# Expert scores of the gathered tokens: fetched as rows of 128 floats and picked out on VectorE

## The edit

The gelu values are stored as three rows of 128 floats per expert (tokens of block 0, tokens of block 1, and the last 128 of the 288, of which the last 32 are the sample tokens), with two stores for each one of before. A gather fetches for each token the whole row of its expert, 512 bytes instead of 4. Four gathers make a lot, there are two lot buffers, and GpSimd issues a lot after every fourth row gather, two lots ahead of its use. For each lot VectorE multiplies with the identity (or a mask of 32 columns), sums along the row, and multiplies with the route weights. The lot buffers take the room of four of the eight gelu buffers of the dense pass and of the second output buffer YT; so the turns of the gathered output are placed differently between the chunks.

```diff
-    GB = [AR[:, C_OH + TD * i:C_OH + TD * (i + 1)] for i in range(8)]
+    GB = [AR[:, C_OH + TD * i:C_OH + TD * (i + 1)] for i in range(4)]
+    mask4 = AR[:, C_DOT + TG + TSA:C_DOT + TG + 2 * TSA]
+    EB = [AR[:, C_OH + 1024 + 512 * i:C_OH + 1024 + 512 * (i + 1)].rearrange("p (k t) -> p k t", k=4) for i in range(2)]
...
-    gelus = nc.dram_tensor("gelu_rows", [NK * NK * TG, 1], F32, kind="Internal").ap()
-    gstore = gelus.rearrange("(k i j t) o -> k j i (t o)", i=4, j=NK, t=TG)
+    gelus = nc.dram_tensor("gelu_rows", [NK * NK * 3, P], F32, kind="Internal").ap()
+    gstore = gelus.rearrange("(k i j b) t -> k j i (b t)", i=4, j=NK, b=3)
...
-    YT = {0: AR[:, C_OH:C_OH + DM], 1: AR[:, C_OH + DM:C_OH + 2 * DM], 4: AR[:, C_OH:C_OH + DM]}
+    YT = AR[:, C_OH:C_OH + DM]
...
-    ag_st = [Sig(f"gelu_rows_stored{b}", 16 * 16) for b in range(2)]
-    el_ld = [Sig(f"picked_gelu_loaded{c}", 16 * TSA) for c in range(NROW // TSA)]
-    a_v = Sig("expert_act_ready", NK, 8)
+    ag_st = [Sig(f"gelu_rows_stored{b}", 16 * 32) for b in range(2)]
+    el_ld = [Sig(f"picked_gelu_loaded{c}", 16 * NROW // 2) for c in range(2)]
+    el_us = Sig("picked_gelu_used", NROW // 4)
+    a_v = Sig("expert_act_ready", NK, 4)
...
             with g.Fori(0, 16) as k:
                 for b in range(2):
                     g.wait_ge(sg_s.sem, sg_s.at(l, k * 2 + (b + 1)))
-                    g.dma_start(gstore[k * 2 + b], SG[b]).then_inc(ag_st[b].sem, 16)
+                    g.dma_start(gstore[k * 2 + b][:, :, 0:2 * P], SG[b][:, :, 0:2 * P]).then_inc(ag_st[b].sem, 16)
+                    g.dma_start(gstore[k * 2 + b][:, :, 2 * P:3 * P], SG[b][:, :, TG - P:TG]).then_inc(ag_st[b].sem, 16)
             for b in range(2):
-                g.wait_ge(ag_st[b].sem, ag_st[b].at(l, 16 * 16))
+                g.wait_ge(ag_st[b].sem, ag_st[b].at(l, 16 * 32))
                 g.nop(nofuse=True)
             g.wait_ge(ex_r.sem, ex_r.at(l, 1))
             g.nop(nofuse=True)
 
-            def picked_gelu(n):
-                blk, k = gathered(n)
-                g.indirect_dma_start(DOT[:, GCOL[blk] + k:GCOL[blk] + k + 1], None, gelus,
-                                     bass.IndirectOffsetOnAxis(ap=EIX[blk][:, k:k + 1].bitcast(U32), axis=0)).then_inc(el_ld[n // TSA].sem, 16)
-
-            for n in range(2 * TSA):
-                picked_gelu(n)
+            def picked_gelus(lot):
+                if lot >= 2:
+                    g.wait_ge(el_us.sem, el_us.at(l, lot - 1))
+                    g.nop(nofuse=True)
+                for j in range(4):
+                    blk, k = gathered(4 * lot + j)
+                    g.indirect_dma_start(EB[lot % 2][:, j, :], None, gelus,
+                                         bass.IndirectOffsetOnAxis(ap=EIX[blk][:, k:k + 1].bitcast(U32), axis=0)).then_inc(el_ld[lot % 2].sem, 16)
+
+            picked_gelus(0)
+            picked_gelus(1)
             g.wait_ge(vn_ld.sem, vn_ld.at(l, 16 * NK))
             g.nop(nofuse=True)
             for n in range(NROW):
-                if n + 2 * TSA < NROW:
-                    picked_gelu(n + 2 * TSA)
                 blk, k = gathered(n)
                 if n >= 4:
                     g.wait_ge(row_us.sem, row_us.at(l, n - 3))
                     g.nop(nofuse=True)
                 g.indirect_dma_start(ROW[n % 4], None, vrows,
                                      bass.IndirectOffsetOnAxis(ap=IDX[:, GCOL[blk] + k:GCOL[blk] + k + 1], axis=0)).then_inc(row_ld[n % 4].sem, 16)
+                if n % 4 == 3 and n // 4 + 2 < NROW // 4:
+                    picked_gelus(n // 4 + 2)
...
             with pe.Fori(0, 3) as d:
                 for b in range(2):
                     out_chunk(d, b)
+            turned(0, 0)
             out_chunk(3, 0)
-            turned(0, 0)
             turned(1, 1)
             out_chunk(3, 1)
             turned(2, 4)
...
-                    if n % TSA == 0:
-                        cols = slice(GCOL[blk] + k, GCOL[blk] + k + TSA)
-                        v.wait_ge(el_ld[n // TSA].sem, el_ld[n // TSA].at(l, 16 * TSA))
+                    if n % 4 == 0:
+                        cols, b = slice(GCOL[blk] + k, GCOL[blk] + k + 4), n // 4 % 2
+                        x0, own = (0, ident[:, :]) if blk < NT else (P - TSA, mask4)
+                        v.wait_ge(el_ld[b].sem, el_ld[b].at(l, 64 * (n // 8 + 1)))
                         v.nop(nofuse=True)
+                        picks = EB[b][:, :, x0:P]
+                        tt(picks, picks, bc(own.unsqueeze(1), [P, 4, P - x0]), ALU.mult)
+                        v.drain()
+                        NV.tensor_reduce(DOT[:, cols], picks, AX.X, ALU.add)
+                        v.drain()
                         tt(DOT[:, cols], DOT[:, cols], GW[:, cols], ALU.mult)
-                        v.drain()
+                        v.drain().then_inc(el_us.sem, 1)
...
+            v.wait_ge(oh_mm.sem, oh_mm.at(l, 64))
+            v.nop(nofuse=True)
+            ts(mask4, iota[:, 0:TSA], pcol[:, 1:2], None, ALU.is_equal)
             for n, blk in enumerate((0, 1, 4)):
                 cp(EIX[blk], IDX[:, GCOL[blk]:GCOL[blk] + (P if blk < NT else TSA)])
                 v.drain()
-                ts(EIX[blk].bitcast(U32), EIX[blk], float(TG), pcol[:, n:n + 1], ALU.mult, ALU.add)
+                ts(EIX[blk].bitcast(U32), EIX[blk], 3.0, float(n), ALU.mult, ALU.add)
...
-                tt(WB[:, i_, :], WB[:, i_, :], GB[i_ % 8], ALU.mult).then_inc(a_v.sem, 1)
+                tt(WB[:, i_, :], WB[:, i_, :], GB[i_ % 4], ALU.mult).then_inc(a_v.sem, 1)
...
-                        s_.wait_ge(a_v.sem, a_v.at(l, k * 8 + (b * 4 + j + 1 - 8)))
-                        act(GB[b * 4 + j], PS[:, 2 + j % 2, 0:TD], ACT.Gelu_apprx_tanh).then_inc(gl_s.sem, 1)
+                        s_.wait_ge(a_v.sem, a_v.at(l, k * 8 + (b * 4 + j + 1 - 4)))
+                        act(GB[j], PS[:, 2 + j % 2, 0:TD], ACT.Gelu_apprx_tanh).then_inc(gl_s.sem, 1)
...
-                copy(YT[blk], htk(blk)).then_inc(ya_s.sem, 1)
+                copy(YT, htk(blk)).then_inc(ya_s.sem, 1)
 
             s_.wait_ge(a_v.sem, a_v.at(l, NK))
             gathered_copy(1, 0)
+            s_.wait_ge(yt_mm.sem, yt_mm.at(l, 1))
             gathered_copy(2, 1)
-            s_.wait_ge(yt_mm.sem, yt_mm.at(l, 1))
+            s_.wait_ge(yt_mm.sem, yt_mm.at(l, 2))
             gathered_copy(3, 4)
```

More of the change, by code:

```diff
@@ L183, in build @@
     epsc = sb("epsc", [P, 3])
-    pcol = sb("pcol", [P, 3])
+    pcol = sb("pcol", [P, 2])
     rs8 = sb("rs8", [P, 2, HB])
@@ L1120, in turned @@
                 for c in range(DC):
-                    src = YT[blk][:, c * P:(c + 1) * P]
+                    src = YT[:, c * P:(c + 1) * P]
                     if blk < NT:
@@ L1155, in _ @@
         cp(W[1][:, 0:1].bitcast(U32), pcol[:, 0:1])
-        ts(pcol[:, 1:2], pcol[:, 0:1], float(P), None, ALU.add)
         v.drain()
@@ L1159, in _ @@
         v.drain()
-        cp(pcol[:, 2:3], W[1][:, 0:1].bitcast(U32))
-        v.drain()
-        ts(pcol[:, 2:3], pcol[:, 2:3], float(2 * P), None, ALU.add)
+        cp(pcol[:, 1:2], W[1][:, 0:1].bitcast(U32))
         v.drain()
@@ L1965, in staged @@
                 if j == 0:
-                    s_.wait_ge(ag_st[b].sem, ag_st[b].at(l, k * 16))
+                    s_.wait_ge(ag_st[b].sem, ag_st[b].at(l, k * 32))
                 s_.wait_ge(ring_used[j], tiles_used(l, k * 2 + (G_W + b)))
```

## The computation

```python
def run(xb):                                   # a block of tokens
    q = (xb @ w_q).reshape(blk, PEER_HEADS, 2, PEER_QDIM // 2)
    s = jnp.einsum("thpd,pnd->thpn", q, keys)
    sv, si = lax.top_k(s, PEER_TOPK)
    cand = sv[:, :, 0, :, None] + sv[:, :, 1, None, :]
    cidx = si[:, :, 0, :, None] * N_KEYS + si[:, :, 1, None, :]
    best, pos = lax.top_k(cand.reshape(blk, PEER_HEADS, 256), PEER_TOPK)
    eidx = jnp.take_along_axis(cidx.reshape(blk, PEER_HEADS, 256), pos, axis=-1)
    g = jax.nn.softmax(best, axis=-1)
    act = jax.nn.gelu(jnp.einsum("thkd,td->thk", u_tab[eidx], xb))
    return jnp.einsum("thk,thkd->td", g * act, v_tab[eidx])
```

## Baseline

| | before |
|---|---|
| time, median of 3 runs | 6508.61 us (6508.3 to 6511.84) |
| profiled execution, time and span | 6506.17 us, 6504.6 us |
| TensorE (PE) busy | 6079.0 us, 93% of the span |
| VectorE (DVE) busy | 2341.5 us, 36% |
| ScalarE (ACT) busy | 806.1 us, 12% |
| GpSimd (POOL) busy | 1319.2 us, 20% |
| chain that ended last | PE 90%, DVE 4%, DMA 2%, DVE queue 2% |
| DMA | 1168.83 MB, mean 180 GB/s |
| DMA issues of expert v rows | 2 x 288, of 128 rows each |
| stores of gelu values | 64, 576.0 KB each, 4.0 us to landing |

### One profiled run, no edit

How to read it: one execution, slowest core, us unless ns; L and a number is a source line. 1 busy time by engine, 2 the same in 40 slices (tenths; PEclk the granted TensorE clock), 3 DMA queues, 4 the chain that set the end, 5 groups by cost and what they waited for, 6 DMA issues and landing times.

```text
span 6504.6 us, 82022 instructions
## 1 busy us (share of the span) xinstructions
PE 6079.0 (93%) x27548; PEld 4726.5 (73%) x27548; DVE 2341.5 (36%) x5128; ACT 806.1 (12%) x1476; POOL 1319.2 (20%) x1553
## 2 busy tenths in 40 slices
PE   6998887999899999999979978879999999999998
PEld 3886675527778888888848856755377788888887
DVE  1114232212195325554401142322122943255543
ACT  1101111101112321100011011111011123111000
POOL 0000000120000047775200000011100000477752
PEclk9998895599999999999999988955999999999999
DMA  6882111063144449999769721120531443499996
GB/s 231 259 245 73 44 41 61 16 189 109 52 161 160 142 149 349 343 348 344 291 217 267 229 70 42 40 72 18 176 109 55 172 159 139 169 348 342 350 348 257
DMA packets 642537, 1168.83 MB, mean 180 GB/s; under 512 B 61073, under 2 KB 402065, under 8 KB 641249
## 3 DMA queue, kind: packets, MB, share of 16 engines
q1 hardware_dynamic: 510080, 760.84, 35.2%
q0 software_dynamic: 132192, 404.84, 17.4%
HBM read 1097.87 MB, written 201.82 MB: 200 GB/s over the span
## 4 chain that ended last, share of the span: by engine, by line
PE 90%; DVE 4%; DMA 2%; DVEq 2%; issue 1%; ACT 1%; SPq 0%; ACTq 0%; POOL 0%; POOLq 0%
PE PS L1081 29%; PE PS L1114 14%; PE PS L549 12%; PE PS L625 4%; PE PS L1036 3%; PE PS L743 2%; PE PS L984 2%; PE PS L1057 2%; PE PS L1055 2%; PE PS L1100 2%; PE PS L1017 2%; DMA ring<-in_wst 1%; PE PS L595 1%; PE PS L581 1%; PE PS L921 1%
## 5 line engine op out<-in xcount | busy, mean ns | idle before, releaser
L1081 PE MATMUL PS<-hT,ring 128*128 128x288 f32 (+1 forms) x8192 | 1902.8, 393 | 5.1 <-ACT arena L1787 5.1
L1081 PEld LDWEIGHTS PS<-hT,ring 128*128 128x128 f32 x8192 | 1548.5, 190 | 313.8 <-issue 5.5
L1114 PE MATMUL PS<-arena,ring 128*128 128x256 f32 x4096 | 884.9, 379 | 3.3 <-DVE arena L1743 3.3
L1114 PEld LDWEIGHTS PS<-arena,ring 128*128 128x128 f32 x4096 | 777.9, 190 | 109.7 <-issue 4.1
L1787 ACT ACTIVATE arena<-PS 128x512 f32<-128x512 f32 (+9 forms) x538 | 333.1, 629 | 2751.8 <-DVEq L1775 661.0
L549 PE MATMUL PS<-hT,ring 128*128 128x272 f32 x2816 | 658.1, 393 | 0.0
L549 PEld LDWEIGHTS PS<-hT,ring 128*128 128x128 f32 x2816 | 529.5, 190 | 105.8 <-issue 0.9
L514 POOL DMA_INDIRECT arena<-gelu_rows,hT x512 | 493.3, 963 | 164.5 <-issue 138.4
L625 PE MATMUL PS<-hT,ring 128*128 128x272 f32 x1536 | 414.3, 420 | 35.6 <-ACT arena L1787 35.6
L1634 DVE SCALAR_TENSOR_TENSOR PS<-arena,PS 128x1024 f32<-128x1024 f32 x282 | 363.0, 1287 | 230.0 <-DMA arena<-v_rows,RO 219.9
L1634 DVE SCALAR_TENSOR_TENSOR PS<-hT,arena,PS 128x1024 f32<-128x1024 f32 x288 | 370.5, 1286 | 165.3 <-DMA hT<-v_rows,RO 158.2
(11 more groups left out here) (360 smaller groups left out, 5810.1 us busy)
## 6 DMA issues: line engine op xcount, KB each, us to landing
ring<-in_uv SPq DMA_DIRECT2D x768, 512.0 KB, 5.3
ring<-in_wst SPq DMA_DIRECT2D x312, 512.0 KB, 3.7
v_rows<-in_uv SPq DMA_DIRECT2D x256, 512.0 KB, 6.4
gelu_rows<-arena POOLq DMA_DIRECT2D x64, 576.0 KB, 4.0
arena<-in_ck SPq DMA_DIRECT2D x128, 256.0 KB, 3.5
arena<-in_cvv POOLq DMA_DIRECT2D x128, 256.0 KB, 3.2
gate_tiles<-arena SPq DMA_DIRECT2D x96, 136.0 KB, 1.8
arena<-gate_tiles SPq DMA_DIRECT2D x48, 272.0 KB, 4.1
```

The lines of the kernel that those rows point to most:

```text
L1081: i = mm(PS[:, 2 + s % 2, 0:n], ring[:, s, c, :], src[:, c, :], start=(c == 0), stop=(c == DC - 1))
L1114: i = mm(PS[:, 2 + b, 0:TD], ring[:, s, j, :], WB[:, row, :], start=(row == 0), stop=(row == NK - 1))
```

## A guess before measuring

TensorE was taken to set the time, with the extra gather and VectorE work hidden. Twice the 1.06 us turn plus a little contention, 2 to 3 us in all, gave 6511 us, range 6503 to 6530.

## Measured

New time over old: 1.0035, so close to no change.

The changed kernel takes 6532.01 us (median of 9 runs, 6519.81 to 6536.14) against 6508.08 us for the kernel before: ratio 1.0035, 95% interval 1.0025 to 1.0045, slower by about 23 us. The forecast was 6511 us with a range of 6503 to 6530.

A forecast was written before the change was run, and what follows sets the result against it.

The forecast's parts named there:

- TensorE is not relieved by anything in the change: TensorE's chain, from first dense expert score to last output product, sets the time; the change removes nothing there.
- The price of the lot on VectorE: VectorE per four rows: 0.8 us product, 0.6 sum, 0.3 drains, 1.7 us a lot, 122 us a layer.
- It is tight but fits, so the extra work stays hidden.: Row loop: GpSimd's 10.2 us and VectorE's 6.8 us fit in the schedule's 11.05 us for four rows.
- Much of the lot's work falls into waits for row transfers.: VectorE in the row loop: much of the 1.7 us lot fills time it already spends waiting for row transfers.
- The four score buffers instead of eight: Dense scores: four buffers still give VectorE 13.8 us of lag.
- The first turn out of the shadow: First turn of eight transposes no longer runs in the shadow of a wait: 1.06 us, twice.
- The strongest way to slower: Gather bursts and heavier packets stretch each lot to 11.5 us, about 6546 us; slower by over 0.2% had chance 0.23.

## Looking back

### Why the prediction was wrong

**The main cause.** GpSimd issued the gelu gathers in bursts of four, 5.0 us during which it handed out no row gather, while VectorE's product and sum (a lot, about 1.7 us for every four rows) were added to the same loop of four row buffers. Either alone cost little, with intervals that hold 1 or begin at 1.0002: with the same work and the same traffic but one gather after each row gather (and one lot ahead instead of two) the kernel took 6509.11 us, 1.0008 of the kernel before; without VectorE's product and sum but with the bursts 6503.6 us, 1.0012; the kernel before with bursts alone 6500.38 us, 1.0000. Together they gave 1.0035 (1.0025 to 1.0045), and 1.0051 with each burst moved to a place where GpSimd never waits for a lot. With both, but only 4 bytes fetched per token, it was 1.0020 (1.0011 to 1.0030). VectorE's time to spare from 2480 to 3190 us (its waits for ScalarE and TensorE) tells the same: 169.6 us before, 127.2 with bursts alone, 79.1 with the work and traffic alone, 25.4 (62.7 in layer 1) with the bursts and traffic alone, 2.8 in the changed kernel. Once it was used up, the rows fell behind, and TensorE waited at the first product (6.2 and 6.6 us against 1.64) and before the last chunk (3.7 and 6.3 us against 0.97 before and 1.84 with the gathers one by one).

**TensorE is not relieved by anything in the change.** Right: its busy time was 6079.0 us before and 6090.3 after, and no experiment ended ahead of the kernel before by more than its interval.

**The price of the lot on VectorE, estimated at 1.7 us.** Right for the work itself, a little low for the engine: from the product's start at 2655.21 us to the end of the small product at 2656.89 us it is 1.68 us (0.68 + 0.69 + 0.16 and gaps), and the next row accumulation starts 0.41 us later. The Trainium skill gives (N + 151)/0.96 ns for a float32 tensor_tensor add of N elements (VectorE: DVE Perf Modes, "The TRN2 errata"), so 691 ns for 512; the product here has a median of 684.

**"It is tight but fits, so the extra work stays hidden."** This is the step that failed. The prediction compared sums: 10.2 us of GpSimd and 6.8 us of VectorE in the 11.05 us that the schedule gives to four rows. Both sums were about right (eight gathers in a row took 10.2 us, from 2662.74 to 2672.97 us). But each row buffer goes round a loop, GpSimd's issue, then the transfer (7.3 us), then VectorE, and what one engine does out of turn is added to the loop, even where each engine has time over. With each burst moved two row gathers later, one burst held the gather into a free buffer back by 4.4 us (2925.22 to 2929.65 us), and VectorE then stood idle for 5.40 us. A burst of 5.0 us and a lot of 1.7 us can't both hide behind four buffers. The sums hold for gathers issued one by one, where the same GpSimd work gave 1.0008. One reading behind the step was also too generous: of the 194.8 us that VectorE waited for ScalarE, 73.0 us lie before 2435 us, where no row is accumulated yet.

**"Much of the lot's work falls into waits for row transfers."** Wrong with bursts: VectorE's waits for rows grew, from 157.7 to 240.9 us (2480 to 3190 us), instead of shrinking. With gathers one by one it held beside the products only (2794 to 3190 us), where the waits for rows fell from 145.4 to 102.7 us and the spare time only from 50.9 to 32.5. Beside the dense scores (2480 to 2794 us) the waits for rows rose from 12.4 to 33.8 us, and the spare time fell from 118.7 to 46.6.

**The four score buffers instead of eight.** TensorE's waits don't lie at score tiles but at the end of the pass, where the last tile has to be finished whatever the number of buffers; and with four of them and gathers one by one the pass took 443.84 us, as before (443.83). Harmless, as forecast.

**The first turn out of the shadow, 1.06 us a layer.** Right: 0.87 us a layer, from the first product to the last chunk (390.65 against 389.78 us).

**The strongest way to slower: bursts and heavier packets stretch a lot from 11.05 to 11.5 us, 6546 us.** This was the way that it went, given a share of the 0.23 for slower and priced at 38 us where 23 were measured. Beside the dense scores a lot took 11.26 us in both layers (32 lots from 2439.69 to 2799.89 us in layer 0), so the stretch was about half of the 0.45 us. The price holds no term for the clock, which is a third of the measured loss (below). Of the rival's two halves the bursts decide; with the gathers cut to 4 bytes the kernel still took 1.0020. The Trainium skill says that below 512 bytes the DMA engines do a read-modify-write (DMA: Bandwidth & Descriptors, "Specifications"), by which the 4-byte gathers would be the dearer ones. The runs don't show it: the 4-byte form was not the slower one (1.0020 against 1.0035, with intervals that overlap), and the v rows beside it landed in 6.7 instead of 7.3 us.

**A cost that was left out:** after each of its four longer waits TensorE's granted clock was 0.50 to 0.53 for some microseconds. Before the last chunk of layer 0 it was 0.52 for 6 us (3194 to 3200 us), and 20 matmuls were done where before it was 33. In the profiles, where the changed kernel is 26.9 us longer, this is 9.3 us: 4.2 in the six chunks behind the first products, 1.7 in the turns and 3.4 in the last chunks (59.36 and 58.59 us against 57.26 and 57.25). The longer waits themselves are 15.9 us, and the turn that moved is 1.75.

**Left open:** how the rest divides between the bunching of the transfers, their size and GpSimd's wait for lots. Taking away VectorE's work, the bursts or the bytes gave back 0.23, 0.27 and 0.15 per cent of the 0.35, more than the whole together. That fits a loss that begins only when VectorE's time to spare is used up, but no run was made to show that point. What the bytes gave back can't be told from the noise, since the intervals of 1.0020 and 1.0035 overlap. In the run with the gathers one by one the number of lots ahead was changed too. GpSimd's wait for lots alone is not the cause, since the moved bursts, which have none, took 1.0051; a third lot buffer was not tried.

### What to carry to other kernels

When an in-order engine hands out buffers of a tight loop, put its other work in pieces between the hand-outs: the same gathers gave 1.0035 of the time in bursts and 1.0008 when spread (and one lot ahead instead of two). Don't clear a change by comparing each engine's sum with the period; follow one buffer round its loop, and read how much the consumer waits for what is *not* in the loop (here 169.6 us, then 2.8), as only that is spare. Count the clock too: here a wait of 3 to 7 us also made the work behind it slower, and that was 9.3 of 26.9 us. And where a loss appears only once spare time is used up, remove the suspects one at a time and expect the gains not to add.

### What the runs showed of the hardware

A gather on GpSimd takes 0.94 us and 0.30 us to the next, 1.25 us, whether it fetches 4, 512 or 4096 bytes per token (medians 945 ns, 945 ns, and 943 and 937 ns for the two pairs of row buffers). With the DMA share at 0.94 there was still room: with 512-byte gathers 362 GB/s moved where 4-byte ones gave 343 (2480 to 2790 us), and the v rows took 0.6 us more to landing (7.3 against 6.7 us, 2480 to 3190 us). With the 512-byte gathers one by one 366 GB/s moved and the rows landed in 7.0 us, so the size is not all of that. TensorE's clock stayed at 1.00 across a wait of 1.84 us (gathers one by one, 3181 to 3190 us), and fell to 0.50 to 0.53 after those of 3.72, 6.18, 6.30 and 6.63 us.
